# Activation weights in rows of 272 columns, and a rearranged start, in a two-block fp32 kernel

### What does this kernel compute?

```python
def first_block(x, meta_tokens, ...):
    h = jnp.concatenate([meta, x], axis=1)            # 272 x 2048
    u = rmsnorm(h, norm1_w)
    q, k, v, r, glr, pu = jnp.split(u @ w_in, ...)
    o_gla = rmsnorm(gla_chunked(q, k, v, logg)) * silu(r)
    o_pool = multiscale_pool(pu, pool_w, pool_scale)
    h = h + jnp.concatenate([o_gla, o_pool], -1) @ w_out          # "out"
    h = h + jnp.square(jax.nn.relu(rmsnorm(h) @ mlp_w1)) @ mlp_w2  # "mlp"
    return rmsnorm(h, final_norm_w)[:, 16:]

def second_block(x, mem, ...):
    y = hybrid_mixer(x, ...)       # two attentions, gates, out projection
    x = layer_norm(ALPHA * x + y, ...)
    k, v = jnp.split(mem @ w_kv, 2, axis=-1)          # 2 x 512 columns: "kvk", "kvv"
    y = cross_attention(x @ w_q, k, v) @ w_o          # "qm", "om"
    x = layer_norm(ALPHA * x + y, ...)
    g, u = jnp.split(x @ w_ffn_in, 2, axis=-1)        # 5632 wide: "ffn"
    return layer_norm(ALPHA * x + (silu(g) * u) @ w_ffn_out, ...)
```

### What does the change do?

Two new views, xm and xf, lie over the same memory as xb but in rows of 272; they take the place of xb as the stationary operand in "out" (xm), "om" and the down product of "ffn" (xf). "kvk" and "kvv" keep xb. Some neighbours in the region move to make room. At the start the first weight block comes in two transfers with one of mem between them, the table of functions that has the square root is loaded before the first copy, TensorE turns the identity 18 times before mem arrives and 16 times after its first two steps, and the turns of the third and fourth step move between the two halves of the first pair.

```diff
--- before.py
+++ after.py
@@ -172,6 +172,8 @@
 
         xb = over("xb", [P, FF_CH, 2, SEQ])
         xh = over("xh", [P, DC, 2, TOK])
+        xm = over("xm", [P, DC, 2, TOK])
+        xf = over("xf", [P, FF_CH, 2, TOK])
         xd = over("xd", [P, DC, 2, 264])
         pad = nc.sbuf_tensor("pad", [P, 16384], F32R)
         pad.__enter__()
@@ -252,9 +254,9 @@
         wfin = reg(0, D)
         m2 = reg(2048, 2, SEQ)
 
-        lng, ln_rows = reg(11264, D), reg(13312, D)
-        qx = reg(15360, H_MEM, SEQ)
-        O_MEM = 17
+        lng, ln_rows = reg(12032, D), reg(14080, D)
+        qx = reg(10880, H_MEM, SEQ)
+        O_MEM = 16
 
         sq8 = st[:, 0:8].rearrange("p (a b) -> p a b", a=2)
         bn = st[:, 0:48].rearrange("p (a b c) -> p a b c", a=2, b=4)
@@ -277,6 +279,7 @@
         side_free = [sem(f"side_free{i}") for i in range(BANKS)]
         rows_in = sem("rows_in")
         consts = sem("consts")
+        first_in = sem("first_in")
         mem_in = [sem(f"mem_in{s}") for s in range(4)]
         x_in, meta_in, gw_in = sem("x_in"), sem("meta_in"), sem("gw_in")
         memhi = sem("memhi")
@@ -430,11 +433,17 @@
 
             kvv = chunked(A["w_kv_mem_2"][0])
             b = ph["kvk"].b0
-            for k, before in enumerate(((0,), (1, 2), (3,), ())):
+            for k, before in enumerate(((0,), (2,), (3,), ())):
                 for s in before:
                     mem_part(s)
                 q, kb = k // 2, k % 2
-                load(b + k, 0, [(narrow(b + k), kvv[:, 8 * kb:8 * kb + 8, 256 * q:256 * q + 256])])
+                if k == 0:
+
+                    sp.dma_start(narrow(b)[:, 0:4], kvv[:, 0:4, 0:256]).then_inc(first_in, 16)
+                    mem_part(1)
+                    sp.dma_start(narrow(b)[:, 4:8], kvv[:, 4:8, 0:256]).then_inc(loaded[b % RAW], 32)
+                else:
+                    load(b + k, 0, [(narrow(b + k), kvv[:, 8 * kb:8 * kb + 8, 256 * q:256 * q + 256])])
             for s in range(2):
                 sp.dma_start(ht[:, s], x_v[:, s]).then_inc(x_in, 16)
             groups(ph["kvv"].b0, A["w_kv_mem_2"][0], 512, 1)
@@ -624,7 +633,7 @@
                 if not (isinstance(td, int) and t + td < BANKS):
                     pe.wait_ge(bank_free[t % BANKS], td + t // BANKS)
 
-            def pair(bs, bd, ts, td, rhs, n, blocks=EIGHTS, ready=None, one=False):
+            def pair(bs, bd, ts, td, rhs, n, blocks=EIGHTS, ready=None, one=False, between=None):
 
 
                 for bi, chunks in enumerate(blocks):
@@ -635,6 +644,8 @@
                         for u in range(1 if one else 2):
                             if opens:
                                 open_tile(ts + u, td)
+                            if opens and u == 1 and between is not None:
+                                between()
                             o = tile_ps(ts + u, n)
                             for ci, c in enumerate(chunks[4 * half:4 * half + 4]):
                                 if ready is not None and u == 0:
@@ -754,6 +765,11 @@
 
             pe.wait_ge(consts, 3)
 
+            def spin(n, key):
+
+                for _ in range(n):
+                    nc.tensor.transpose(step_bank(key)[:, 0:P], ident[:], ident[:])
+
             def mem_turn(s):
                 key = ("memT", s)
                 pe.wait_ge(mem_in[s // 2], 16)
@@ -765,8 +781,14 @@
                                                   mem_tok[:, tb, (2 * s + c) * P:(2 * s + c + 1) * P], ident[:])
                 done(ins)
 
-            for s in range(4):
+            spin(18, ("memT", 0))
+            for s in range(2):
                 mem_turn(s)
+            spin(16, ("memT", 2))
+
+            def turn_second():
+                for s in range(2, 4):
+                    mem_turn(s)
 
             def tokens():
 
@@ -797,7 +819,9 @@
                 wait_step_taken(pe, ("memT", c // 2))
 
             side[0] = tokens()
-            straight(ph["kvk"], 0, 2, from_xb, SEQ, ready=mem_chunk)
+            f = ph["kvk"]
+            pair(f.b0, 0, f.t0, 0, from_xb, SEQ, ready=mem_chunk, between=turn_second)
+            straight(f, 1, 1, from_xb, SEQ)
             group(ph["kvv"].b0, 0, ph["kvv"].t0, 0, held(xb))
             finish()
 
@@ -950,7 +974,7 @@
                     pe.wait_ge(gla_lo, c // 4 + 1)
 
             side[0] = turns("n2T", ph["out"].t0)
-            groups(ph["out"], held(xb), POOL_FIRST, ready_mix)
+            groups(ph["out"], held(xm), POOL_FIRST, ready_mix)
             finish()
 
 
@@ -1218,7 +1242,7 @@
                 wait_step_taken(pe, ("mem_o", c))
 
             p0, t0 = 2 * ph["om"].b0, ph["om"].t0
-            kept = held(xb, O_MEM)
+            kept = held(xf, O_MEM)
             rows_ready(0)
             broad_piece(p0, 0, t0, 0, kept, (0, 1), True, False, attended_mem, 0)
             for j in range(2, 4):
@@ -1248,7 +1272,7 @@
                 def hidden(c):
                     pe.wait_ge(xb_lo, XB["ffn"] + g * FF_CH + c + 1)
                 for q in range(1 if g == 1 and i == 1 else 2):
-                    group(fb + 44 + 6 * q, g * 68 + i * 12, ft + 44 + 2 * q, g * 13 + i, held(xb), FF_FOURS,
+                    group(fb + 44 + 6 * q, g * 68 + i * 12, ft + 44 + 2 * q, g * 13 + i, held(xf), FF_FOURS,
                           ready=hidden if q == 0 and i == 0 else None, seed=2 * i + q if g == 0 else None)
 
             def l1_side():
@@ -1279,7 +1303,7 @@
                     ffn_down(g, i)
 
 
-            p0, t0, lhs = 2 * (fb + 68 + 44 + 18), ft + 52 + 44 + 6, held(xb)
+            p0, t0, lhs = 2 * (fb + 68 + 44 + 18), ft + 52 + 44 + 6, held(xf)
             pieces = [c[m:m + len(c) // 2] for c in FF_FOURS for m in (0, len(c) // 2)]
             for k in range(8):
                 broad_piece(p0 + k, 0, t0, 0, lhs, pieces[k], k == 0, False)
@@ -1345,7 +1369,10 @@
                     return
                 if n is None:
                     n = PIECE // 2 if isinstance(pd, int) and bs in ONE_TILE else PIECE
-                act.wait_ge(loaded[bs % RAW], pd * 4 + 32 * (bs // RAW + 1))
+                if ps_ == 0 and isinstance(pd, int):
+                    act.wait_ge(first_in, 16)
+                else:
+                    act.wait_ge(loaded[bs % RAW], pd * 4 + 32 * (bs // RAW + 1))
                 if not (isinstance(pd, int) and ps_ + pd < CUT):
                     act.wait_ge(piece_done, pd + (ps_ - CUT + 1))
                 copy(w_hi[:, ps_ % CUT, 0:n], raw[:, bs % RAW, n * half:n * half + n]).then_inc(hi_made, 1)
@@ -1459,6 +1486,7 @@
                 copy(row_x[:], rstd[:, 0:SEQ]).then_inc(row_x_hi, 1)
 
             act.wait_ge(consts, 3)
+            load_sqrt()
 
             for s in range(8):
                 key = ("memT", s)
@@ -1472,7 +1500,6 @@
                 for t in range(2):
                     w = 96 if t == 0 else 98
                     take(("vec", t), lambda b: copy(vec[:, 96 * t:96 * t + w], b[:, 0:w]))
-                load_sqrt()
                 act.wait_ge(meta_in, 16)
                 nc.scalar.activation(meta_sq, meta_tok, ACT.Square, accum_out=n1s[0:META, 2:3]).then_inc(squares, 1)
                 yield from slots(2)
@@ -1580,7 +1607,7 @@
                     yield from slots((1, 2, 5, 3)[g])
                     for j in (2 * g, 2 * g + 1):
                         act.wait_ge(step_done, steps[("pool", j)] + 1)
-                        copy(xb[:, 8 + j, 0, :], step_bank(("pool", j))[:, 0:SEQ], scale=vec[:, V_PS + j:V_PS + j + 1]).then_inc(pool_hi, 1)
+                        copy(xm[:, 8 + j, 0, 0:SEQ], step_bank(("pool", j))[:, 0:SEQ], scale=vec[:, V_PS + j:V_PS + j + 1]).then_inc(pool_hi, 1)
 
             def ev_r(ts, td, t, i):
                 complete()
@@ -1593,7 +1620,7 @@
             finish()
             for q in range(2):
                 act.wait_ge(gate_g, 3 + q)
-                copy(xb[:, 4 * q:4 * q + 4, 0, :], oT[:, 4 * q:4 * q + 4]).then_inc(gla_hi, 1)
+                copy(xm[:, 4 * q:4 * q + 4, 0, 0:SEQ], oT[:, 4 * q:4 * q + 4]).then_inc(gla_hi, 1)
 
             out_t0 = ph["out"].t0
             side[0] = rms_turns("n2T", out_t0)
@@ -1811,7 +1838,7 @@
             def mem_high(j):
                 key = ("mem_o", j)
                 act.wait_ge(step_done, steps[key] + 1)
-                copy(xb[:, O_MEM + j, 0, :], step_bank(key)[:, 0:SEQ]).then_inc(memhi, 1)
+                copy(xf[:, O_MEM + j, 0, 0:SEQ], step_bank(key)[:, 0:SEQ]).then_inc(memhi, 1)
 
             def mem_norm(j):
                 k = HEADS["mem"] + j
@@ -1874,7 +1901,7 @@
                     act.wait_ge(g_lined, n)
                     nc.scalar.activation(rt[:, 1], rt[:, 0], ACT.Sigmoid, bias=gb[:, t, 1:2]).then_inc(act_half, 1)
                     act.wait_ge(ff_made, n)
-                    copy(xb[:, bass.ds(i * 2 + t // 2, 1), 0, :], ut[:, t // 2:t // 2 + 1, :]).then_inc(xb_hi, 1)
+                    copy(xf[:, bass.ds(i * 2 + t // 2, 1), 0, 0:SEQ], ut[:, t // 2:t // 2 + 1, :]).then_inc(xb_hi, 1)
```

(10 more changed lines are left out.)

### Where does the old version spend its time?

The page is one execution under the profiler, slowest core; times in us unless marked ns, Lnnn a source line. Parts: engine busy times, 40 slices in busy tenths (PEclk is TensorE's granted clock), DMA queues, the critical chain, the costliest instruction groups (busy, mean ns, idle before and its releaser), DMA issues.

```text
span 2650.9 us, 45379 instructions
## 1 busy us (share of the span) xinstructions
PE 2625.2 (99%) x17918; PEld 2426.3 (92%) x17918; DVE 1564.7 (59%) x2139; ACT 1180.3 (45%) x1549; POOL 28.6 (1%) x65
## 2 busy tenths in 40 slices
PE   8999999999999999999999999999999999999998
PEld 7999889889899898898999999988999988999986
DVE  5544755555555555555644566666966654666655
ACT  5543444434444344444444454445544433444442
POOL 1000000000000000000000000000000000000000
PEclk9999999999999999999999999999999999999999
DMA  7664556566566555564434555565576655766653
GB/s 248 177 179 119 172 175 189 186 187 184 191 187 191 188 179 190 173 211 139 147 127 144 158 191 182 182 207 160 155 195 178 174 187 189 185 176 179 190 183 119
DMA packets 467811, 468.78 MB, mean 177 GB/s; under 512 B 9278, under 2 KB 384174, under 8 KB 466894
## 3 DMA queue, kind: packets, MB, share of 16 engines
q1 hardware_dynamic: 465632, 459.31, 57.0%
q0 software_dynamic: 2064, 7.82, 0.9%
HBM read 464.93 MB, written 2.10 MB: 176 GB/s over the span
## 4 chain that ended last, share of the span: by engine, by line
PE 96%; DVE 2%; ACT 1%; issue 0%; DMA 0%; SPq 0%; DVEq 0%; ACTq 0%
PE ps L645 19%; PE ps L647 19%; PE ps L646 19%; PE ps L676 11%; PE ps L675 11%; PE ps L674 11%; PE ps L1039 1%; DVE w_lo L1945 1%; PE ps L1098 1%; PE ps L1092 1%; PE ps L735 0%; DMA region<-in_mem 0%; PE ps L1063 0%; PE ps L1130 0%; PE ps L1134 0%
## 5 line engine op out<-in xcount | busy, mean ns | idle before, releaser
L1945 DVE TENSOR_TENSOR w_lo<-raw,w_hi 128x1024 fp32r<-128x1024 f32 (+1 forms) x876 | 1052.8, 1210 | 858.5 <-ACT w_hi L1337 855.5
L1337 ACT ACTIVATE w_hi<-raw 128x1024 fp32r<-128x1024 f32 (+1 forms) x876 | 910.1, 1046 | 1011.8 <-PE ps L647 527.6
L645 PE MATMUL ps<-xa,w_hi 128*128 128x256 f32 (+2 forms) x4032 | 1151.6, 286 | 1.4 <-DVE w_lo L1945 1.4
L647 PE MATMUL ps<-xa,w_lo 128*128 128x256 f32 (+2 forms) x4032 | 1139.3, 283 | 0.0
L646 PE MATMUL ps<-xa,w_hi 128*128 128x256 f32 (+2 forms) x4032 | 1135.8, 282 | 0.0
L645 PEld LDWEIGHTS ps<-xa,w_hi 128*128 128x128 f32 x4032 | 760.1, 189 | 12.3 <-issue 9.5
L646 PEld LDWEIGHTS ps<-xa,w_hi 128*128 128x128 f32 x4032 | 763.8, 189 | 1.5 <-issue 0.5
L647 PEld LDWEIGHTS ps<-xa,w_lo 128*128 128x128 f32 x4032 | 761.9, 189 | 0.0
L674 PE MATMUL ps<-w_hi,xb 128*128 128x512 f32 x532 | 211.1, 397 | 0.2 <-DVE xb L2607 0.2
L676 PE MATMUL ps<-w_hi,xb 128*128 128x512 f32 x532 | 209.9, 395 | 0.0
L675 PE MATMUL ps<-w_lo,xb 128*128 128x512 f32 x532 | 209.8, 394 | 0.0
(11 more groups left out here) (318 smaller groups left out, 2024.0 us busy)
## 6 DMA issues: line engine op xcount, KB each, us to landing
raw<-in_mlp_w SPq DMA_DIRECT2D x128, 1024.0 KB
raw<-in_w_in SPq DMA_DIRECT2D x106, 1024.0 KB
raw<-in_w_ffn_in SPq DMA_DIRECT2D x176, 512.0 KB
raw<-in_w_ffn_out SPq DMA_DIRECT2D x40, 1024.0 KB
raw<-in_w_out SPq DMA_DIRECT2D x32, 1024.0 KB
raw<-in_w_kv_mem SPq DMA_DIRECT2D x8, 1024.0 KB
raw<-in_w_o_dsa SPq DMA_DIRECT2D x8, 1024.0 KB
raw<-in_w_o_moba SPq DMA_DIRECT2D x8, 1024.0 KB
```

The lines of the kernel that those rows point to most:

```text
L645: nc.tensor.matmul(o, hi, x_hi, start=opens and ci == 0, stop=False)
L647: ins = nc.tensor.matmul(o, lo, x_hi, start=False, stop=closes and ci == 3)
L1337: return nc.scalar.activation(dst, src, ACT.Copy, **kw)
L1945: V.tensor_tensor(w_lo[:, ps_ % CUT, 0:n], raw[:, bs % RAW, n * half:n * half + n], w_hi[:, ps_ % CUT, 0:n].bitcast(F32), ALU.subtract).th ...
```

### What were the times without the change?

| | |
|---|---|
| median of 3 runs | 2653.31 us (2651.44 to 2653.71) |
| profiled execution | 2652.97 us, span 2650.9 us |
| TensorE matmul busy | 2625.2 us, 99% |
| TensorE weight load busy | 2426.3 us |
| VectorE, ScalarE busy | 1564.7 us, 1180.3 us |
| chain that ended last | TensorE 96% |
| matmuls at L674 with xb, xh, xa as weights | 532, 512, 192 (L675 and L676 each as many) |
| matmuls at L1294 with xb as weights | 12 (L1295 and L1296 each as many) |
| longest waits of TensorE | 8.2 us for mem from memory (L764), 4.0 us at the end (L1305) |

### What happened to the run time?

Run time stayed within half a per cent, down by 0.16%.

| | before | after |
|---|---|---|
| median of 20 runs | 2652.86 us | 2648.22 us |
| lowest, highest | 2650.59, 2653.71 us | 2647.19, 2649.41 us |
| span of the profiled execution | 2650.9 us | 2645.4 us |

The ratio after to before is 0.9984, with a 95% interval of 0.9977 to 0.9991: faster by 0.16%, 4.2 us by the ratio. The page of the changed kernel has 34 more matmuls and one table load fewer; except for the values product (kvv), the matmuls with xb as weights now read xf and xm.

A forecast was written before the change was run, and what follows sets the result against it. The prediction took TensorE, busy 99% of the span, to bound the kernel. It summed 3.6 us from the rows and 2.0 us from the head to 5.6 us, so about 2647.7 us, range 2644.8 to 2651.0.

The forecast's parts named there:

- TensorE sets the time: Whole kernel: TensorE busy 99% of the span, the chain of waits 96% TensorE; only shortening its matmul row or early waits counts.
- 1536 matmuls, 2.4 ns each, 3.6 us from the rows: Matmuls with activations as weights: 512 of 544 triples go from 256-element to 272-element rows, gaining 3.6 us wholly on the path.
- The rival: Matmuls reading xb: the extra 2.4 ns comes from its place or neighbours, not its rows, so nothing returns; no separate chance.
- The start gives 2.0 us: Head of the kernel: earlier half block, earlier table load and turned identity together gain about 2.0 us.
- the first weight matmul was foreseen near 9.7 us: Head: piece 0 should start near 9.7 us and run fast, against a first weight matmul at 11.73 us before.
- the fourth piece near 22.0: Head: piece 3, at 23.87 us before, put near 22.0 by the chain of ScalarE and VectorE copies and pieces.
- the first matmul gains 3 to 4 us: Head: the first matmul was said to gain 3 to 4 us, of which the head gives only about 2.0 us.
- later weights and x come early enough: After the head: later weights and x arrive early enough, estimated from the bytes moved; no size of its own.
- The size of the whole: Whole kernel: 5.6 us gained, about 2647.7 us; faster by over 0.2% 0.52, within 0.2% 0.45, slower 0.03.
- The way to the other side: Head and rows: transposes and split transfer delay, head costs 1 us, rows return nothing, 2654.3 us; slower overall given 0.03.
- the added turns of the identity delay the real ones: Head: the added transposes queue ahead of real turns, one part of a case where the head costs 1 us.
- the other half of the split weight block: Head: the split weight transfer delays its other half, one part of a case where the head costs 1 us.

### Why was the prediction partly right?

**What made the kernel faster.** The rows of 272 did. With them alone the kernel took 2648.88 us against 2652.90 (ratio 0.9985), and in the trace TensorE gained 3.36 us in the products that load those activations as weights. With all of the change but these rows it gained nothing in them and lost 0.38 us in one. The whole change has the ratio 0.9984 (0.9977 to 0.9991), 2648.22 us.

**TensorE sets the time.** This was right. It was 99% busy before and after, and a gain in a down product of the last block was still there at the last matmul.

**1536 matmuls, 2.4 ns each, 3.6 us from the rows.** The prediction read this from the spacing of two buffers that the kernel before already had. It was right in where the time comes from and near in size: 3.3 us. The spacing, 232.3 to 233.3 ns before, fell to between 230.0 and 230.3 ns. The 96 matmuls of the small product with the memory's output, in the sum at 0.2 us, gained only 0.01 to 0.04 us: where one follows on another they start 232.0 ns apart with either rows, and why the new rows don't help there is open. The rival, that the place of the buffer or its neighbours makes rows of 256 slow, fell for the places that the change gives: with rows of 256 and all else of the change kept, the pace was 232.4 to 233.3 ns. But place is not without effect: rows of 256 moved by 64 bytes gained 0.72 us in the out stage, with 229 ns a matmul in its later part. Why a layout is fast is open.

**The start gives 2.0 us.** This step was wrong. Its first half roughly held: the first weight matmul was foreseen near 9.7 us and came at 9.71, the fourth piece near 22.0 and came at 22.16, and at the end of the keys the lead was 1.72 us. The hit on 9.7 is in part luck, as the same start gave 9.58 to 10.55 us in five executions, and leads of 0.90 to 1.86 us. The remark that the first matmul gains 3 to 4 us does not fit the prediction's own numbers, 11.73 less 9.7. What failed is the sentence that later weights and x come early enough. That was estimated from bytes moved, and nothing in the sum stood for the order in which ScalarE takes its work. ScalarE makes the high part of the first weight block of the values product before it squares x for the norm; that block's last part landed at 32.13 us before and 32.25 us after; the DMA share of the first 25 us is 0.97 in the kernel before. The norm and the turns of x follow, and in no trace did the first product with x start sooner than 36.4 us after ScalarE took the block, about 68.7 us here. The kernel before started it at 69.21 us, so 0.55 us of the lead was left. When half of that block was not transferred, and its part of the product left out, a lead of 1.86 us at the end of the keys was kept, 1.84 us. Even the 0.55 us is no proven gain of the start: the kernel with the old start and the new rows reached this product at 68.74 us, 0.08 us behind the changed kernel, and the start alone ran at a ratio of 0.9995 (0.9986 to 1.0005).

**The size of the whole.** 5.6 us was forecast, with a change of more than 0.2% put a little above one within 0.2%. It came to 4.2 us by the ratio and 4.6 us by the medians, inside the range but within 0.2%. That 2647.7 us was missed by only 0.5 us is in part luck: the forecast of the gain was 1.0 us too large, and the median of the kernel before fell from 2653.31 us in 3 runs to 2652.86 us in 20. The parts that the traces show make 3.3 + 0.55 = 3.9 us. The 20 times of each kernel lie in two groups, which the ratio mixes: before, 8 up to 2651.44 us and 12 from 2652.06 us; after, 10 up to 2647.79 us and 10 from 2648.66 us. The lower groups have medians 3.7 us apart, the upper ones 4.4 us. The profiled execution of the kernel before, with the clock drop of 1.5 us after the wait in the query product of the cross attention, lies in its upper group, and that of the changed kernel, without the drop, in its lower one. That the drop makes the groups is likely but not shown, since only profiled executions show the stretch.

**The way to the other side.** The prediction feared that the added turns of the identity delay the real ones. They did so by 0.09 us: mem was turned at 5.73 us instead of 5.64. It also feared for the other half of the split weight block; the second piece started at 15.21 us instead of 16.94. The added turns were needed. Without them the first twelve weight matmuls started mostly 0.21 us apart, the pace that the same kind of matmul has elsewhere at a granted clock of 0.50, which is TensorE's lower level of 1.2 GHz, and the first product with x came at 70.03 us, later than in the kernel before (one execution). The Trainium skill, in "TensorE: Matmul & The Clock Gate", section "What's actually happening", names the same two levels, 1.2 GHz from idle and 2.4 GHz once busy; the pace of 0.21 us, then 0.12 us, agrees.

### What carries over to other kernels?

When one buffer is loaded as weights for thousands of matmuls, read the spacing of the starts for each buffer and compare layouts that the kernel already has; 2.4 ns in 230 can be read there, while the mean duration, some 393 ns, is not the distance. Look at more than one part of a stage, as the pace of one layout can change within it. Before counting a gain at the start, follow the in-order queue of each helper engine to the next transfer that it must wait for: here the lead that survived was the slack to that landing. Profile a start more than once before crediting a change of half a microsecond to it. Set two traces side by side by matmul number: this splits 4 us out of 2650 into stages, where the runs alone resolve only about 2 us.

### What did the runs show that was not expected?

- The layout of the stationary operand changes the pace, and only rows of 272 fp32 elements kept 230.0 to 230.3 ns through the three long products; in the small one with the memory's output they too had 232.0. 256 gives 232.3 to 233.3 ns, 264 gives 232.5, 268 gives 231.3 to 232.3, and parts 1024 bytes apart with chunks 2176 bytes apart 231.8. Rows of 256 with the base moved by 64 bytes give 233.3 ns in the first 144 matmuls of the out stage and 229.0 ns behind the turns that follow them. Why is open; in all of these the weight load itself lasts 188 ns.
- Rows of 256 have more than one pace. In the first down product they ran at 232.3 ns before and mostly at 233.3 ns with the rows left as they were and the rest changed, a loss of 0.38 us over 528 matmuls, with the activations at the same addresses. In the out stage of the kernel before they ran at 233.3 ns up to the first turns and at 232.5 ns behind them.
- A matmul of 512 columns with a new weight load each time took 230.0 ns with rows of 272, and 229.0 ns at best, at a granted clock of 1.00. The Trainium skill, in "TensorE: Matmul & The Clock Gate", section "Back-to-back issue gap", has N / 2.4 + 2.5 ns for an isolated gap, 215.8 ns here as an estimate, and a still shorter one in a sustained stream; the measurement decides, and it is 13 to 14 ns above the first.
- The Trainium skill, in "SBUF — State Buffer", section "Who interferes with whom", gives the moving operand and the weight load a read port each, independent of one another. If the layout of the weights alone changes the pace of pairs of the two by 3 ns, something else than the number of ports is at work; the runs don't show what.
